# Input projection of a hybrid block: column ranges of 256, 512 and 512 in place of 448, 448 and 384

## The edit

The three column ranges of the ten wide feature tiles become the context's 256 columns and the latent stream's two halves of 512. The order of jobs and their numbers stay.

```diff
 FEATS = (18, 19, 20, 21) + tuple(range(6)) + tuple(range(10, 18)) + tuple(range(6, 10))
-THIRDS = ((0, 448), (448, 896), (896, ALL))
 HALVES = ((CTX, CTX + HALF), (CTX + HALF, ALL))
+THIRDS = ((0, CTX), *HALVES)
 
 
 def lat_jobs():
```

## What the kernel has to compute

```python
h = rmsnorm(x, g_mix_pre[l]) * (1.0 + sc_m) + sh_m
hc = rmsnorm(xc, g_mix_pre[l]) * (1.0 + csc_m) + csh_m
...
p = h @ w_in
pc = hc @ w_in
y_hy = hyena_mixer(p[..., :s1], hy_conv_w, hy_conv_b, hy_filt, hy_bias).astype(h.dtype)
qkv = p[..., s1:s2].reshape(B, L, 3, NA_HEADS, NA_HEAD_DIM)
qkv_c = pc[..., s1:s2].reshape(B, Lc, 3, NA_HEADS, NA_HEAD_DIM)
y_na = na_latent(qkv[:, :, 0], qkv[:, :, 1], qkv[:, :, 2], qkv_c[:, :, 1], qkv_c[:, :, 2], na_rpb, rows)
y_lru, yc_lru = lru_mixer(p[..., s2:], pc[..., s2:], *lru_params, with_ctx_out)
y = jnp.concatenate([y_hy, y_na, y_lru], axis=-1) @ w_out
```

## Baseline

| | before |
|---|---|
| time, median of 3 runs | 1397.95 us (1397.52 to 1398.43) |
| the profiled execution | 1397.16 us, span 1395.3 us |
| TensorE busy | 1349.2 us, 97% of the span |
| VectorE, ScalarE, GpSimd busy | 66%, 41%, 43% |
| chain that ended last | TensorE 86%, VectorE 5%, ScalarE 3% |
| granted TensorE clock, mean | 0.991 of full speed |

### Profiler output for the unedited kernel

How to read it: one execution, slowest core, us unless ns; L and a number is a source line. 1 busy time by engine, 2 the same in 40 slices (tenths; PEclk the granted TensorE clock), 3 DMA queues, 4 the chain that set the end, 5 groups by cost and what they waited for, 6 DMA issues and landing times.

```text
span 1395.3 us, 19491 instructions
## 1 busy us (share of the span) xinstructions
PE 1349.2 (97%) x7559; PEld 1106.3 (79%) x7559; DVE 922.9 (66%) x1230; ACT 571.3 (41%) x954; POOL 593.2 (43%) x333
## 2 busy tenths in 40 slices
PE   5999999999999899999989999999999999999997
PEld 1579767899988788888868888888888878888886
DVE  6764747895772888744688737777777745566522
ACT  4672564222222777843444443333333223443221
POOL 3363221144152855266334445555455534444442
PEclk9999999999999999999999999999999999999998
DMA  8952211413212444544445684645455346642332
GB/s 320 340 181 71 55 46 31 136 31 120 62 31 74 130 133 131 153 139 151 139 126 167 196 274 147 188 132 171 146 156 160 112 155 227 214 155 84 122 120 87
DMA packets 220486, 195.73 MB, mean 140 GB/s; under 512 B 13107, under 2 KB 179393, under 8 KB 220139
## 3 DMA queue, kind: packets, MB, share of 16 engines
q1 hardware_dynamic: 218403, 187.51, 43.0%
q10 hardware_dynamic: 1992, 6.99, 1.4%
HBM read 160.88 MB, written 33.98 MB: 140 GB/s over the span
## 4 chain that ended last, share of the span: by engine, by line
PE 86%; DVE 5%; ACT 3%; issue 1%; DMA 0%; SPq 0%; DVEq 0%; ACTq 0%
PE ps L2709 14%; PE ps L2409 12%; PE ps L2241 9%; PE ps L2712 7%; PE ps L2414 6%; PE ps L2669 5%; PE ps L2733 5%; PE ps L2246 5%; PE ps L2672 3%; PE ps L2737 3%; PE ps L2572 2%; PE ps L2549 2%; PE ps L2510 1%; PE ps L2427 1%; ACT pr L1156 1%
## 5 line engine op out<-in xcount | busy, mean ns | idle before, releaser
L1365 POOL TENSOR_TENSOR w_lo<-raw,w_hi 128x1024 fp32r<-128x1024 f32 x84 | 206.2, 2456 | 263.4 <-ACT w_hi L875 263.3
L1385 POOL TENSOR_TENSOR w_lo<-raw,w_hi 128x1024 fp32r<-128x1024 f32 x21 | 88.6, 4219 | 220.3 <-ACT w_hi L1020 220.3
L1481 POOL TENSOR_TENSOR wlo<-wsum,whi 128x512 fp32r<-128x512 f32 x88 | 121.6, 1383 | 118.0 <-ACT whi L1260 118.0
L2709 PE MATMUL ps<-t_hi,whi 128*128 128x512 f32 x440 | 171.2, 389 | 0.0
L2709 PE MATMUL ps<-t_lo,whi 128*128 128x512 f32 x440 | 171.2, 389 | 0.0
L875 ACT ACTIVATE w_hi<-raw 128x1024 fp32r<-128x1024 f32 x84 | 88.9, 1059 | 194.6 <-PE ps L2246 82.3
L2409 PE MATMUL ps<-ha_hi,w_hi 128*128 128x512 f32 (+2 forms) x432 | 163.5, 379 | 3.1 <-ACT p_hy L1027 2.8
L2409 PE MATMUL ps<-ha_lo,w_hi 128*128 128x512 f32 (+2 forms) x432 | 161.2, 373 | 0.0
L2712 PE MATMUL ps<-t_hi,wlo 128*128 128x512 f32 x440 | 117.6, 389 | 0.0
L1260 ACT ACTIVATE whi<-wsum 128x512 fp32r<-128x512 f32 x88 | 55.4, 632 | 148.1 <-PE ps L2712 118.6
L2414 PE MATMUL ps<-ha_hi,w_lo 128*128 128x512 f32 (+2 forms) x432 | 98.9, 371 | 0.0
(11 more groups left out here) (350 smaller groups left out, 2954.0 us busy)
## 6 DMA issues: line engine op xcount, KB each, us to landing
raw<-in_ffn_w_gu SPq DMA_DIRECT2D x66, 512.0 KB, 5.4
raw<-in_ffn_w_down SPq DMA_DIRECT2D x38, 512.0 KB, 4.7
ada1x<-in_ada_w SPq DMA_DIRECT2D x32, 512.0 KB, 4.0
raw<-in_w_in SPq DMA_DIRECT2D x22, 512.0 KB, 4.0
act_d<-ab SPq DMA_DIRECT2D x44, 256.0 KB, 2.3
ada<-in_ada_w SPq DMA_DIRECT2D x4, 2048.0 KB, 21.9
raw<-in_w_out SPq DMA_DIRECT2D x16, 512.0 KB, 3.7
p_d<-st SPq DMA_DIRECT2D x22, 256.0 KB, 2.1
```

What stands on the lines that cost most here:

```text
L1365: pool.tensor_tensor(w_lo[:, b, :], raw[:, b, :], w_hi[:, b, :].bitcast(F32), ALU.subtract).then_inc(lo_done, 1)
L1385: pool.tensor_tensor(w_lo[:, b, :], raw[:, b, :], w_hi[:, b, :].bitcast(F32), ALU.subtract).then_inc(llo, 1)
L1481: pool.tensor_tensor(wlo[r][:], src, whi[r][:].bitcast(F32), ALU.subtract).then_inc(wl_ok, 1)
L2709: pe.matmul(dst, whi[r][:, j * P:(j + 1) * P], x[:, j, :], start=j == 0 and x is t_hi[r], stop=False)
```

## Measured

The kernel now needs 0.8% more time.

| | before | after |
|---|---|---|
| time, median (5 runs each) | 1397.52 us (1396.54 to 1398.43) | 1408.62 us (1406.31 to 1411.60) |
| ratio, 95% interval | | 1.008 (1.0065 to 1.0094) |
| the profiled execution | 1397.16 us, span 1395.3 us | 1409.58 us, span 1407.8 us |
| TensorE busy | 1349.2 us | 1354.5 us |
| granted TensorE clock, mean | 0.991 | 0.984 |

The account below looks back on a forecast made before the run. The prediction took TensorE's nearly gapless matmul streaming as the bound: 2 us less from streaming, 1 us back at the first feature tile with a context range, giving 1397.0 us, 8 times in 10 between 1393.8 and 1401.0 us.

Parts of the forecast that it names:

- The pitch at 256 columns: Ten wide feature tiles: 256-column matmuls start about 121 ns apart, by a straight line through 227 ns (512) and 174 (384).
- The weight load, whose exposure was named as the strongest way to a slower kernel: 256-column matmuls too short to hide the next load: pitch stays 174 ns, 13 us more, near 1410 us; slower by >0.2%: 0.17.
- The 2 us gained from streaming: Ten wide feature tiles: three ranges cost 575 ns per matmul position against 584, times 240, about 2 us less.
- The 1 us given back at the first key tile: First context-range tile: TensorE waits 0.5 us for VectorE's convolution; less of ScalarE's 1.03 us eviction is covered, another 0.5.
- Evictions, held to be off the path: Evictions of the feature tiles' products come in fewer pieces; claimed off the path, with no term in the sum.
- the first sentence of the prediction: Where the change acts, TensorE streams almost without a gap, so matmul pitch at each width sets the time.
- the two engines that it named: At the first context-range tile: VectorE, whose convolution transposes wait for, and ScalarE, whose eviction the next transform needs; 0.5 us each.

## Afterwards

### Why the prediction was wrong

**The main cause.** The new ranges make the third product of a feature tile (24 matmuls with the third column range) 512 columns wide, where it was 384. VectorE's run for the second long convolution, some fifty operations with two inputs in SBUF and no gap between them, begins during the third product of the third value tile from the end (the value tiles are four feature tiles of the projection). At that product's end ScalarE evicts it and copies the high part of the last value tile's weights, and then GpSimd is asked for their low part, one subtraction of 128x1024 numbers. It now comes 4.25 us into VectorE's run, and came 2.71 us into it: 16 + 8 matmuls of 512 columns take 5.44 us (3.63 + 1.81 in the chain of work that ended last) against 4.17 us (2.78 + 1.39) for 384, which is 1.27 us, and the eviction 1.12 us against 0.87. At 2.71 us the subtraction got in and took 2.64 us; at 4.25 us it was held, and took 23.2 us, until VectorE's chain ran empty, that is, until the program had VectorE wait for its own last operation. TensorE stood idle for 7.9 us for it and then had the clock's lower level (0.50 granted, 1.2 GHz) for some matmuls: sixteen of 512 columns took 5.49 us instead of 3.63, and eight of 256 columns 2.08 instead of 0.96. That is 7.9 + 1.9 + 1.1 = 10.9 us. With 0.8 us of other new waits, and 1.2 to 2.0 us gained by the widths (both below), it makes 9.7 to 10.5 us, against 9.9 us by which the input projection is longer in the trace; the medians of the kernel's time differ by 11.1 us.

Three runs show that it is this and not the widths. With the new ranges and one added wait for an empty chain on VectorE, at a point that only lets GpSimd in earlier, the kernel took 1397.8 us (before, on the same chip: 1398.4). With the same three widths in the order 512, 512, 256 the subtraction came 1.03 us into the run, took 2.52 us, and the kernel took 1395.6 us, 0.17% faster than before (interval 0.03% to 0.30%). With 384, 384 and 512, no narrow range at all, it came 4.27 us into the run, was held for 23.2 us, and the kernel took 1406.3 us.

The Trainium skill says on its page "SBUF — State Buffer", section "Who interferes with whom", that a VectorE instruction with two inputs in SBUF contends with a GpSimd instruction that reads SBUF, and in its section "Summary: rules for kernel authors" that the second one to issue then blocks fully until the first finishes. The traces agree that one of the two stands still while the other works: a VectorE operation that takes 0.68 us took 2.77 us while GpSimd's subtraction went through. The page tells of one instruction against another; that a whole run of some forty VectorE operations can pass ahead of one waiting GpSimd instruction is what these runs add. Whether it takes two inputs in SBUF no run here tests.

**The pitch at 256 columns (121 ns from one matmul's start to the next, by a straight line): right.** It is 0.12 us in the trace. The weight load, whose exposure was named as the strongest way to a slower kernel (13 us, 1410 us), is hidden at this width too. The measured 1408.6 us lies near that 1410 us by coincidence; the mechanism is another.

**The 2 us gained from streaming (575 ns for three ranges against 584, 240 times): right, or somewhat large, and only seen without the hold.** With the order 512, 512, 256, where nothing was held too long, the input projection took 326.7 us instead of 328.7. With the ranges of the change and the added wait on VectorE it took 328.3 us, 0.8 us of it new waits, which leaves a gain of 1.2.

**The 1 us given back at the first key tile, where transposes wait for VectorE's convolution and TensorE now arrives earlier: right in kind, somewhat large.** TensorE's wait for the convolution grew by 0.5 us, as forecast, and the transform waited 0.3 us for ScalarE, where 0.5 was expected. That is 0.8 us against 1.

**Evictions, held to be off the path: right for TensorE's own waits, but not for GpSimd's request.** The third product's eviction by ScalarE stands ahead of the copy of the next weights, so its 0.25 us more are part of the 1.5 us by which the subtraction came later into VectorE's run.

**The step that failed** is the first sentence of the prediction: that TensorE streams almost without a gap, so the time is set by how fast the matmuls follow each other. That holds as long as the weights' low parts come in time, and their slack was not looked at: the sum has no term for a wait of TensorE for GpSimd, and that wait was 7.9 us, with 3.0 us of the lower clock behind it. The page of the profile before had the sign of it, and the trace the long ones themselves:

```profile
L1365 POOL TENSOR_TENSOR w_lo<-raw,w_hi 128x1024 fp32r<-128x1024 f32 x84 | 206.2, 2456 | 263.4 <-ACT w_hi L875 263.3
L1385 POOL TENSOR_TENSOR w_lo<-raw,w_hi 128x1024 fp32r<-128x1024 f32 x21 | 88.6, 4219 | 220.3 <-ACT w_hi L1020 220.3
```

```profile
308.78 14.36 POOL L1385 TENSOR_TENSOR w_lo<-raw,w_hi 128x1024 fp32r<-128x1024 f32 x1 [4.42 <-ACT w_hi L1020]
```

GpSimd's subtraction of 128x1024 numbers has a mean of 2456 ns in the feed-forward (line 1365) and 4219 ns in this stretch (line 1385), the same operation and shape, so some of the 21 were held for long. One of them took 14.36 us and another 11.22. They cost nothing before, because nobody waited for them yet. The prediction counted how the change moves TensorE and the two engines that it named, and left out that it also moves the moment at which GpSimd asks.

### What to carry to other kernels

When two groups of the same operation and shape have different means, find the long ones and what holds them, even where no engine waits for them: such a time is a delay that depends on the moment, and a change of the schedule by a microsecond or two can turn it into a wait. Here a long run of two-input operations on VectorE was a closed door for GpSimd work that TensorE needed. Each of three ways out removed the loss: to let the chain run empty at a chosen point (1397.8 us), to give that piece of work to VectorE (1398.7 us), or to order the work so that GpSimd asks before the run has got going (1395.6 us). And a change of tile widths changes not only the sum of the products but which of them is long: the same widths in two orders lay 0.2% below and 0.8% above the kernel before.

### What the runs showed of the hardware that was not expected

- GpSimd got in at once (2.5 to 2.8 us in all) when it asked between 1.03 and 3.13 us after the first butterfly of one of VectorE's runs, and was held to the next empty chain when it asked after 3.65 us (14.36 us, in the kernel before) or more. What closes the door between 3.13 and 3.65 us isn't shown.
- Held GpSimd work is let in when VectorE waits for its own chain to be empty, even if that leaves VectorE idle for less than 0.1 us (384.40 to 384.44 us after the change). VectorE then stands for some 2 us (its next operation took 2.45 us instead of 0.42), about the length of the subtraction.
- Matmuls of 256 columns start every 0.12 us with a new weight load each, against 0.227 us at 512 columns, so some 5% more per column, though the record of one weight load is 0.19 us long.
